# Split products of a streaming encoder: one wide matmul per high tile against two narrow ones that accumulate in the lows' columns

**Profiler page.** The page is one execution under the profiler, slowest core; times in us unless marked ns, Lnnn a source line. Parts: engine busy times, 40 slices in busy tenths (PEclk is TensorE's granted clock), DMA queues, the critical chain, the costliest instruction groups (busy, mean ns, idle before and its releaser), DMA issues.

```text
span 356.7 us, 8971 instructions; the slowest of 8 cores (353.5 to 356.8 us)
## 1 busy us (share of the span) xinstructions
PE 343.3 (96%) x3124; PEld 327.5 (92%) x3124; DVE 268.8 (75%) x690; ACT 236.6 (66%) x564; POOL 181.4 (51%) x350
## 2 busy tenths in 40 slices
PE   6989999989999999999999999999999999989993
PEld 6986499979999999999999999999999999989992
DVE  4189885356878877889995888573878778879982
ACT  4177743865778778789884443294787777779850
POOL 1249981263666667642433554372676666571320
PEclk9999999989999999999999999999999999999998
DMA  7999999976999999999999999889999999999001
GB/s 195 314 339 345 325 314 321 318 250 248 272 316 281 268 299 326 328 343 345 307 336 331 344 330 314 279 258 350 328 331 300 325 309 317 310 325 311 37 3 62
DMA packets 30174, 103.00 MB, mean 289 GB/s; under 512 B 4561, under 2 KB 5457, under 8 KB 30033
## 3 DMA queue, kind: packets, MB, share of 16 engines
q1 hardware_dynamic: 28224, 100.49, 87.5%
q10 hardware_dynamic: 1906, 1.95, 2.0%
HBM read 101.58 MB, written 0.84 MB: 287 GB/s over the span
## 4 chain that ended last, share of the span: by engine, by line
PE 60%; ACT 13%; issue 11%; DVE 8%; DMA 4%; POOL 2%; SPq 1%; POOLq 0%; DVEq 0%; ACTq 0%
PE psum L512 23%; PE psum L528 18%; PE psum L542 9%; ACT conv_in L885 5%; DMA ring<-slabs 4%; PE psum L641 4%; PE psum L575 4%; ACT psum L892 3%; DVE factor L1367 2%; DVE psum L1369 2%; ACT hidden L899 2%; DVE psum L1364 2%; ACT w_hi L845 1%; POOL sumsq L1079 1%; DVE late L1339 1%
## 5 line engine op out<-in xcount | busy, mean ns | idle before, releaser
L512 PE MATMUL psum<-xg,ring 128*128 128x138 f32 (+3 forms) x1024 | 136.6, 288 | 2.4 <-DMA ring<-slabs 2.3
L1339 DVE SCALAR_TENSOR_TENSOR late<-ring,w_hi 128x1024 f16<-128x1024 f32 x104 | 130.9, 1279 | 0.0
L512 PEld LDWEIGHTS psum<-xg,ring 128*128 128x128 f32 x1024 | 127.5, 192 | 3.5 <-DMA ring<-slabs 2.7
L845 ACT ACTIVATE w_hi<-ring 128x1024 fp32r<-128x1024 f32 x104 | 106.8, 1050 | 4.3 <-issue 3.2
L528 PE MATMUL psum<-x_split,w_hi 128*128 128x272 f32 (+1 forms) x480 | 75.4, 298 | 1.2 <-POOL x_split L1088 1.2
L528 PEld LDWEIGHTS psum<-x_split,w_hi 128*128 128x128 f32 x480 | 63.4, 189 | 1.6 <-ACT w_hi L845 1.1
L1095 POOL TENSOR_TENSOR result<-silu,factor 128x104 f32<-128x104 f32 (+1 forms) x44 | 21.4, 486 | 59.2 <-ACT silu L950 48.9
L528 PE MATMUL psum<-hidden,w_hi 128*128 128x272 f32 (+1 forms) x352 | 50.4, 293 | 0.0
L1096 POOL COPY new_f<-conv_in 128x4 f32<-128x4 f32 x44 | 48.1, 1093 | 0.0
L528 PEld LDWEIGHTS psum<-hidden,w_hi 128*128 128x128 f32 x352 | 45.3, 189 | 0.0
L542 PE MATMUL psum<-x,late 128*128 128x136 f16 (+1 forms) x480 | 39.1, 223 | 0.0
(11 more groups left out here) (122 smaller groups left out, 421.4 us busy)
## 6 DMA issues: line engine op xcount, KB each, us to landing
ring<-slabs SPq DMA_DIRECT2D x184, 512.0 KB, 7.5
late<-slabs SPq DMA_DIRECT2D x4, 512.0 KB, 20.4
mix_w<-mix ACTq DMA_DIRECT2D x1, 828.0 KB
hv<-xv_in SPq DMA_DIRECT2D x1, 768.0 KB, 12.3
x_all<-x_in SPq DMA_DIRECT2D x4, 168.0 KB, 3.4
ln_v_rows<-lnv ACTq DMA_DIRECT2D x1, 384.0 KB, 8.7
y<-hv SPq DMA_DIRECT2D x1, 268.0 KB, 2.1
const<-consts ACTq DMA_DIRECT2D x1, 258.0 KB, 9.1
```

Source lines behind the costliest of these rows:

```text
L512: last = nc.tensor.matmul(psum[:, bank(*key), 0:n], tile(FIRST_TILE[key] + k), rhs(k), start=k == 0, stop=k == ks - 1)
L845: nc.scalar.activation(w_hi[:, s % SPLIT_DEPTH, :], slab(n), ACT.Copy, scale=W_SCALE).then_inc(w_hi_ready, 1)
L1339: dve.scalar_tensor_tensor(w_lo[:, i, :], slab(SPLIT_SLABS[s]), W_SCALE, w_hi[:, i, :].bitcast(F32), ALU.mult, ALU.subtract).then_inc(w_lo ...
```

**Starting point.**

| what | value |
|---|---|
| time, median of 3 runs | 359.92 us |
| the profiled execution's own time / its span | 358.93 us / 356.7 us |
| TensorE matmuls (PE), busy | 343.3 us (96%), 3124 instructions |
| TensorE weight loads (PEld), busy | 327.5 us (92%), 3124 instructions |
| VectorE, ScalarE, GpSimd, busy | 268.8, 236.6, 181.4 us |
| HBM traffic over the span | 287 GB/s |
| granted TensorE clock, mean of the core | 0.988 |
| chain that ended last | PE 60%, ACT 13%, issue 11%, DVE 8%, DMA 4% |

**Task.**

```python
h = rmsnorm(x, norm_mix[l])
# layer 0: convolution module and spatial gating, from h @ w_in, then @ w_out
# layer 1:
bg, cg, hx = split(h @ w_in_c, 3)
x = x + (bg * causal_dwconv(cg * hx, past_c, conv_w)) @ w_out_c
# both layers:
h = rmsnorm(x, norm_ffn[l])
g, up = split(h @ w_up, 2)                      # D_FF = 2816
x = x + (silu(causal_dwconv(g, past_f, conv_w)) * up) @ w_down
```

**Modification.** A high tile becomes two float32r matmuls with the same weights, one over the high half of x and one over the low half (134 to 136 columns each), and both add into the PSUM columns that the low tiles add to. A finished split product is one column range, and every reader takes it with one instruction: ScalarE's copies to `low_sum`, their semaphore and VectorE's adds are gone.

```diff
--- before.py
+++ after.py
@@ -143,7 +143,6 @@
 SPLIT_SLABS = sorted({t // 8 for key in SPLIT_PRODUCTS
                       for t in range(FIRST_TILE[key], FIRST_TILE[key] + K_TILES[key[0]])})
 SPLIT = {n: s for s, n in enumerate(SPLIT_SLABS)}
-LOW_PRODUCTS = [key for key in SPLIT_PRODUCTS if key[0] != "down"]
 SPLIT_DEPTH = 5
 
 HIGHS_AHEAD, LOWS_AHEAD = 4, 2
@@ -320,7 +319,6 @@
         w_lo = late[:, FF * T // 2:halves // 2].bitcast(F16).rearrange("p (i n) -> p i n", i=SPLIT_DEPTH)
         x_split = sbuf("x_split", KD * 2 * T, F32R)[:].rearrange("p (m n) -> p m n", m=KD)
         x16 = sbuf("x16", KD * T, F16)[:].rearrange("p (m n) -> p m n", m=KD)
-        low_sum = sbuf("low_sum", 2 * T)[:].rearrange("p (i n) -> p i n", i=2)
         conv_in = sbuf("conv_in", DEPTH3 * 2 * LAST_STEP + DEPTH3 * P)[:]
         CIN_PITCH = 2 * LAST_STEP + P
         conv_out = sbuf("conv_out", DEPTH3 * C_OUT)[:].rearrange("p (i n) -> p i n", i=DEPTH3)
@@ -452,7 +450,6 @@
         w_lo_ready = sem("w_lo_ready")
         w_hi_used = sem("w_hi_used")
         w_lo_used = sem("w_lo_used")
-        low_read = sem("low_read")
         y_ready = sem("y_ready")
         square_ready = sem("square_ready")
         dve_step = sem("dve_step")
@@ -516,7 +513,7 @@
 
             def highs(key, both, tiles, ready=None, used=1):
 
-                ks, first, o = K_TILES[key[0]], FIRST_TILE[key], base(*key)
+                first, o = FIRST_TILE[key], base(*key)
                 if tiles[0] == 0:
                     bank_free(key)
                 n = (first + tiles[0]) // 8
@@ -525,8 +522,10 @@
                     at = (first + k) % 8 * P
                     if ready:
                         ready(k)
-                    high = nc.tensor.matmul(psum[:, bank(*key), 0:2 * (T - o)], w_hi[:, SPLIT[n] % SPLIT_DEPTH, at:at + P],
-                                            both[:, k, 0:2 * (T - o)], start=k == 0, stop=k == ks - 1)
+                    for h, part in enumerate((high_part(both, k, o), low_part(both, k, o))):
+                        high = nc.tensor.matmul(psum[:, bank(*key), 0:T - o], w_hi[:, SPLIT[n] % SPLIT_DEPTH, at:at + P],
+                                                part, start=k == 0 and h == 0, stop=False,
+                                                skip_group_check=True)
                 if used:
                     high.then_inc(w_hi_used, used)
 
@@ -540,7 +539,8 @@
                     if ready:
                         ready(k)
                     low = nc.tensor.matmul(psum[:, bank(*key), 0:T - o], w_lo[:, SPLIT[n] % SPLIT_DEPTH, at:at + P],
-                                           half[:, k, o:T], start=False, stop=False, skip_group_check=True)
+                                           half[:, k, o:T], start=False, stop=k == K_TILES[key[0]] - 1,
+                                           skip_group_check=True)
                 if tiles[-1] == K_TILES[key[0]] - 1:
                     low.then_inc(tile_done, 1)
                 elif at == 7 * P and LOWS_USED[SPLIT[n]][0]:
@@ -867,16 +867,6 @@
                 nc.scalar.activation(a_gate[:, c, SEG_A:T], conv0[:, c, A_COLS - SEG_B:A_COLS], ACT.Silu,
                                      scale=cst("ln_a_g", c), bias=cst("ln_a_b", c)).then_inc(a_out, 1)
 
-            def read_low(*key):
-
-                i = LOW_PRODUCTS.index(key)
-
-                if i >= 2:
-                    act.wait_ge(evacuated, emptied(*LOW_PRODUCTS[i - 2]))
-                act.wait_ge(tile_done, done(*key))
-                n, skip = T - base(*key), begin(*key) - base(*key)
-                nc.scalar.activation(low_sum[:, i % 2, skip:n], psum[:, bank(*key), n + skip:2 * n], ACT.Copy).then_inc(low_read, 1)
-
             def gap(l, j):
 
                 act.wait_ge(evacuated, emptied("g", l, j))
@@ -941,7 +931,6 @@
                         act.wait_ge(silu_done, FF * l + j - 1)
                     gap(l, j)
                     tap0(q, cst("conv_f_w", 3 * (FF * l + j)), begin("up", l, j), conv_psum(q))
-                    read_low("up", l, j)
                     act.wait_ge(conv_done, q + 1)
 
                     if q >= DEPTH3:
@@ -973,10 +962,8 @@
             next_norm(2, ("down", 0))
             for c in range(KD):
                 split_highs("hx", c)
-                read_low("hx", c)
                 split_highs("bg", c)
                 tap0(UNIT_C + c, cst("conv_c_w", 3 * c), begin("bg", c), conv_out[:, (UNIT_C + c) % DEPTH3, :])
-                read_low("bg", c)
             act.wait_ge(result_ready, UNIT_C + KD)
             act.dma_start(c_state, new_c[:]).then_inc(stored, 16)
             next_norm(3, ("outc",))
@@ -1363,14 +1350,12 @@
                 dve.wait_ge(first_tap, q + 1)
                 n = step(dve.scalar_tensor_tensor(out, cin(q)[:, 1 + o:1 + C_OUT], weight(1), out, ALU.mult, ALU.add))
                 own = factor[:, q % DEPTH3, o:T]
-                high, low = read_split(*key)
-                added = step(dve.tensor_tensor(own, high, low, ALU.add))
+                both = read_split(*key)
+                dve.scalar_tensor_tensor(own, both, SUM_SCALE * H_SCALE * scale, r[:, o:T], ALU.mult,
+                                         ALU.mult).then_inc(evacuated, 1)
                 dve.wait_ge(dve_step, n)
                 dve.scalar_tensor_tensor(out, cin(q)[:, 2 + o:2 + C_OUT], weight(2), out, ALU.mult,
                                          ALU.add).then_inc(conv_done, 1)
-                dve.wait_ge(dve_step, added)
-                dve.scalar_tensor_tensor(own, own, SUM_SCALE * H_SCALE * scale, r[:, o:T], ALU.mult,
-                                         ALU.mult).then_inc(evacuated, 1)
 
             def half(out, own):
 
@@ -1401,21 +1386,11 @@
 
             def read_split(*key):
 
-                out = read(*key)
-                n, skip = T - base(*key), begin(*key) - base(*key)
-                if key[0] == "down":
-                    return out[:, skip:n], out[:, n + skip:2 * n]
-                i = LOW_PRODUCTS.index(key)
-                dve.wait_ge(low_read, i + 1)
-                return out[:, skip:n], low_sum[:, i % 2, skip:n]
+                return read(*key)[:, begin(*key) - base(*key):T - base(*key)]
 
             def scaled_split(out, *key):
-                high, low = read_split(*key)
                 o = begin(*key)
-                own = out[:, o:T]
-                n = step(dve.tensor_tensor(own, high, low, ALU.add))
-                dve.wait_ge(dve_step, n)
-                dve.scalar_tensor_tensor(own, own, SUM_SCALE * H_SCALE, r[:, o:T], ALU.mult,
+                dve.scalar_tensor_tensor(out[:, o:T], read_split(*key), SUM_SCALE * H_SCALE, r[:, o:T], ALU.mult,
                                          ALU.mult).then_inc(evacuated, 1)
 
             def down(l):
@@ -1427,19 +1402,12 @@
                         if SPLIT_SLABS[s] == FIRST_TILE["down", l, 0] // 8 + LOWS_AHEAD:
                             hidden_half(l, FF - 1)
                     own = x[:, m, frames(begin("down", l))]
+                    dve.scalar_tensor_tensor(own, read_split("down", l, m), SUM_SCALE, own, ALU.mult,
+                                             ALU.add).then_inc(evacuated, 1)
                     if norm == 4 and m == KD - 1:
-                        out, n_frames = read("down", l, m), T - begin("down", l)
-                        n = step(dve.scalar_tensor_tensor(own, out[:, 0:n_frames], SUM_SCALE, own, ALU.mult, ALU.add))
-                        dve.wait_ge(dve_step, n)
-                        dve.scalar_tensor_tensor(own, out[:, n_frames:2 * n_frames], SUM_SCALE, own, ALU.mult,
-                                                 ALU.add).then_inc(evacuated, 1)
                         dve.wait_ge(evacuated, emptied("down", l, m))
                         dve.tensor_tensor(square[:, m, frames(LEAD)], own, own, ALU.mult).then_inc(square_ready, 1)
                         break
-                    high, low = read_split("down", l, m)
-                    n = step(dve.scalar_tensor_tensor(own, high, SUM_SCALE, own, ALU.mult, ALU.add))
-                    dve.wait_ge(dve_step, n)
-                    dve.scalar_tensor_tensor(own, low, SUM_SCALE, own, ALU.mult, ALU.add).then_inc(evacuated, 1)
                     if m and norm < 4:
                         x_half(norm, m - 1)
                 if norm < 4:
```

**Outcome.** The kernel now needs 20.8% more time.

The changed kernel takes 435.48 us (median; 433.42 us at best) against 359.92 us: ratio 1.2082, 95% interval 1.2035 to 1.2128, slower by 75.6 us. The profiled execution has a span of 433.1 us (356.7 before). In some runs the cores of one die are granted a lower clock (one of the three runs of the changed kernel took 481.66 us so); such runs are in the medians, but not in the ratios.

The account below looks back on a forecast made before the run. The prediction took TensorE's matmuls to bound the kernel where the change acts: 359.9 us, plus 76 us for 832 high tiles at 91 ns more, minus 0.5 us at the readers, about 435 us; 8 times in 10 between 418 and 460 us.

Parts of the forecast that it names:

- That the load would show, not the columns: High tiles: two 136-column matmuls stream 57 ns each, so weight loads must show; 216 ns a tile instead of 125.
- two other cases: Second matmul finds weights in array: about 359 us (within 2%: 0.04); or narrow float32r streams at float32's 113 ns or slower.
- The price of a load: High matmuls: 108 ns each estimated; 100 ns would give +62 us, 121 ns +97 us.
- the lower bound: Unhidden load of 128 weight columns: 100 ns at 0.78 ns a column, from matmuls with one moving column; +62 us.
- The sum: Whole kernel: 359.9 + 76 (832 x 91 ns) - 0.5 = about 435 us.
- What bounds the kernel where the change acts: Through up, hx, bg and down products, the chain lies on TensorE's matmuls, one after another.
- The readers: Savings in ScalarE's copies and VectorE's adds are off the path; perhaps 0.5 us counts at the last product's end.
- The weight stream: Slower TensorE gives the weight stream more time, so no new DMA wait.

**Why the prediction was right.**

The main cause: the change issues the same 832 float32r weight tiles twice, and a matmul that waits for a load of 128 four-byte weight columns takes TensorE 112 ns at its full clock. One matmul of 272 columns (113 ns of streaming) hides such a load; a matmul of 136 columns (57 ns) does not. A high tile went from 1.00 / 8 = 125 ns to 1.74 / 8 = 218 ns in the up products, and from 2.83 / 22 = 129 ns to 4.92 / 22 = 224 ns in layer 0's down products. The kernel went from 359.92 to 435.48 us.

- **That the load would show, not the columns.** The prediction said that two narrow matmuls would go at the pace of their loads. Runs bear this out from four sides. With only the cut into two matmuls made, and the old PSUM columns and readers kept, the kernel took 434.87 us. With the pairs in float16, whose loads are short, it took 359.10 us, as before. With a quarter of the pairs' columns left out it took 436.05 us. With twice the columns in every high matmul it took 458.0 us, 13.5 ns a matmul more. The prediction's two other cases are ruled out. The second matmul did not find its weights in the array: there are 3956 loads for 3956 matmuls, and the high ones last 192 ns on average, 189 before. Nor did narrow float32r matmuls stream at the pace of float32: that would be 113 ns for 136 columns, close to the 112 ns measured, but matmuls of 68 columns took 112 ns too. No run changed the number of weight columns of a float32r matmul, so that it is the load, and no other fixed cost of a four-byte matmul, rests on the plain float32 matmuls below, whose price goes by their weight columns.
- **The price of a load.** The prediction put it between 100 ns, from the matmuls with one moving column, and 121 ns, and took 108 ns, a point between the two without a working of its own. Measured were 109 ns on average in the runs of sixteen behind a float32 product (1.74 / 16) and 112 ns in runs of 44 (4.92 / 44); each matmul behind the first of a run took 112 ns, with 136 columns as with 68. So the point was 1 to 4 ns too low, and that it was no more is partly luck; the lower bound was 9 to 12 ns too low. That bound rested on a misread row. Eight matmuls with one moving column and 84 weight columns took 0.53 us, and the prediction divided by eight; but the first of them has its load hidden by the instruction before. The trace of before also has sixteen of them:

```profile
60.50 1.13 PE psum L592 x16
```

  Eight more take 1.13 - 0.53 = 0.60 us, 75 ns each and not 66. With 96 weight columns the seven behind the first take 0.60 / 7 = 86 ns each (76 by the same division for 84). That is 10 ns for 12 columns, 0.83 ns or two cycles for each, which makes 112 to 113 ns for 128: the rows had the price. The Trainium skill, "TensorE: Matmul & The Clock Gate", section "LDWEIGHTS (loading the stationary operand)", puts a load at its columns divided by 1.2 GHz. That gives an estimate of 107 ns for 128 columns. The trace agrees with it in the price of a column and lies 5 ns above it in the whole, at the full clock. At the half level a matmul of 68 columns took 212 ns, and there the measurement decides. The Trainium skill, "TensorE: Matmul & The Clock Gate", section "Weight-path perf modes — Fast Weight Load (FWL) and DoubleRow", says that the fast load is on for 128 weights of a type other than FP32. This fits the float16 pairs, at 60 ns a matmul and 97 to 99 ns a load, against 109 to 112 ns and 192 ns for float32r, whose loads the profile lists as f32.
- **The sum.** 832 tiles at +91 ns gave +76 us; measured were +75.6 us. TensorE's busy time rose by 77.4 us (343.3 to 420.7), 93 ns a tile. Some of it was given back, as TensorE waited less for other engines. In layer 1's channel mixer its busy time before was 75.99 of 76.90 us and 27.64 of 28.00 us, and after it was 90.96 of 90.96. So part of the closeness is luck: two small errors that cancel, a price 2 ns a tile too low and a gain from shorter waits that the sum did not have.
- **What bounds the kernel where the change acts.** The prediction had the chain on TensorE's matmuls through all of the up, hx, bg and down products. For layer 1's up products that was wrong. The chain before went around there between ScalarE and VectorE, 3.30 us for each pair of g and up, beside TensorE that was also full. A part of the chain (start us, us, what), then the stretches of before that hold layer 1's up and down products (stretch and length in us, busy us and instructions of PE, PEld, DVE, ACT and POOL, granted clock, DMA share, GB/s):

```profile
252.88 0.66 ACT conv_in L885 x2
253.54 0.02 issue
253.57 0.39 ACT psum L892
...
256.18 0.66 ACT conv_in L885 x2
```

```profile
244.10:321.00 76.90, 75.99 (x726) 74.38 (x726) 60.88 (x179) 56.56 (x154) 47.94 (x89) 1.00 0.99 320
321.00:349.00 28.00, 27.64 (x297) 26.95 (x296) 25.19 (x33) 20.54 (x32) 7.21 (x7) 1.00 0.36 116
```

  Two chains of nearly the same length ran side by side. A slower TensorE adds its loss in full, less the waits it had. A faster one gained little: with the pairs in float16 TensorE was busy for 5.8 us less than before the change, and the ratio of the times was 0.9998. The direction of this change made the misreading harmless.
- **The readers.** The prediction took them as off the path but for 0.5 us at the end. TensorE's last wait for VectorE fell from 0.86 to 0.53 us, a gain of 0.33 us; with the old readers and the matmuls cut in two the time was the same within its interval.
- **The weight stream.** The prediction said that it would bring no new wait, and it brought none. In most of layer 0's channel mixer and in layer 1's mixer the DMA share fell from 0.97 and 0.95 to 0.91 and 0.73, and the only wait of TensorE for a slab is the first one of the kernel, before (2.1 us) as after (2.8 us). The stretches before, then after, in the same columns:

```profile
79.31:165.00 85.69, 85.64 (x810) 83.72 (x811) 69.52 (x190) 65.11 (x165) 48.90 (x90) 1.00 0.97 302
...
185.47:241.97 56.50, 56.50 (x538) 55.53 (x538) 40.60 (x104) 28.61 (x67) 28.09 (x61) 1.00 0.95 311
```

```profile
79.83:190.00 110.17, 110.17 (x1073) 110.17 (x1074) 70.55 (x171) 65.59 (x148) 31.46 (x92) 1.00 0.91 262
...
217.81:286.15 68.34, 68.34 (x667) 68.34 (x666) 37.11 (x86) 26.12 (x51) 26.28 (x59) 1.00 0.73 221
```

**What to carry to other kernels.**

Price a matmul instruction as at least the longer of its columns and its weight load, with the load of its own type. Here a float32r matmul behind a load of 128 weight columns took 112 ns at 2.4 GHz with 68, 104 and 136 moving columns, and 124 ns with 272, while float16 pairs of 136 columns lost nothing. An estimate of where the load stops to show is 112 x 2.4 = 269 moving columns at most; no run had a width between 136 and 268. So narrow float32r products that share weights belong in one instruction, and saving VectorE and ScalarE instructions paid nothing where TensorE was full. When a price is taken from a run of a few instructions, leave out the first, whose load the instruction before it can hide: that was the difference between 66 and 75 ns. The busy line alone does not show the loss (PE 96% before, 97% after): compare the distance between instructions in the chain with the time of their columns.

**What the runs showed that was not expected.**

The granted clock fell where thin float32r matmuls ran. In the kernel with each high matmul at 66 or 68 columns and as many instructions as the changed kernel, TensorE was busy without a gap from 100 to 400 us. From 100 to 150 us, in layer 0's up products, where such matmuls alternate with full float32 ones, every core had a clock of 1.00. From 171 to 215 us, in the down products, where they alternate with float16 ones alone, the cores had 0.51 to 0.69 on average, with long stretches at the 1.2 GHz level. The time was 508.51 us, 73 us more than with twice the columns, and in each of its four runs every core had a mean clock between 0.81 and 0.88. With 104 of the columns, or with all of them, every core of the profiled run kept its full clock through the down products. What about the thin matmuls brings the clock down was not tried.
